# The root of a group norm, taken with tokens on partitions instead of across the free axis

### What is the reference?

```python
def ssd_mixer(u, w_in, conv_w, conv_b, dt_bias, a_log, d_skip, norm_w, w_out, h0, conv0):
    n, l, _ = u.shape
    z, xbc, dt_raw = split_sizes(u @ w_in, SSD_SPLITS)
    xbc, conv_new = causal_conv(xbc, conv0, conv_w, conv_b)
    xbc = jax.nn.silu(xbc)
    ...
    y, h_new = ssd_scan(xs, dt, a, bm, cm, h0g)
    y = y + d_skip.astype(jnp.float32).reshape(SSD_GROUPS, SSD_HEADS_PER_GROUP, 1) * xs.astype(jnp.float32)
    y = y.reshape(n, l, SSD_D_INNER) * jax.nn.silu(z.astype(jnp.float32))
    yg = y.reshape(n, l, SSD_GROUPS, SSD_D_INNER // SSD_GROUPS)
    yg = yg * lax.rsqrt(jnp.mean(yg * yg, axis=-1, keepdims=True) + NORM_EPS)
    y = (yg.reshape(n, l, SSD_D_INNER) * norm_w.astype(jnp.float32)).astype(u.dtype)
    h_new = h_new.reshape(n, SSD_HEADS, SSD_HEAD_DIM, SSD_STATE).astype(h0.dtype)
    return y @ w_out, h_new, conv_new
```

### What was edited?

SUM is one item instead of two: five products with the squares of 128 tokens as weights and one column of ones moving, which leave the sums of 544 tokens as 128x5 numbers, tokens on partitions. VectorE scales and inverts these, and ScalarE takes the root (RT) and writes five diagonal matrices, the identity scaled by a column of roots. In a new item BR, of two halves, products of ones with the diagonals spread the roots over all partitions, 512 and 32 tokens; ScalarE copies them to `var`, and the normalizing instructions read it as before. The list has three items in the banks per group, where it had two, and FN comes two slots later.

```diff
--- before.py
+++ after.py
@@ -1973,7 +1973,8 @@
 SCAN_AT = (24, 58, 92, 131)
 SCAN_LEN = (34, 34, 34, 34)
 GATE_AT = ((55, 56, 61, 63), (93, 96, 99, 103), (134, 136, 141, 143), (158, 160, 162, 163))
-FINISH = [(-0.5, ("ZA",)), (2, ("SUM", 0)), (3.1, ("SUM", 1)), (4.5, ("FN", 0)), (5.01, ("FN", 1)), (8.1, ("YS", 0)), (11.1, ("YS", 1))]
+FINISH = [(-0.5, ("ZA",)), (2, ("SUM",)), (3.1, ("RT",)), (5.1, ("BR", 0)), (5.2, ("BR", 1)), (6.5, ("FN", 0)), (7.01, ("FN", 1)),
+          (8.1, ("YS", 0)), (11.1, ("YS", 1))]
 FINISH_AT = (65, 105, 144, 175)
 PAR_AT = (1, 12, 50, 86)
 
@@ -2020,7 +2021,7 @@
 SSD_EVENTS = ssd_events()
 SLOTS = SSD_EVENTS[-1][0] + 1
 BANKED = ("PAR", "DT", "TD", "NW", "AC", "AT", "AS", "CB", "BT", "CS", "BS", "HT", "TB", "TX", "X", "YD", "OS", "ST", "HN", "YO",
-          "FS", "SUM")
+          "FS", "SUM", "BR")
 RING = [(item, e) for _, item, e in SSD_EVENTS if item[0] in BANKED]
 BANKS = 3
 
@@ -2110,6 +2111,9 @@
         tmp = m.sb("tmp", [P, GW])
         own_te = m.sb("own_te", [NS, HG, NB])
         var = m.sb("var", [P, TOK])
+        root = m.sb("root", [P, TT])
+        root_diag = m.sb("root_diag", [P, LAST, P])
+        root_diag_s = m.sb("root_diag_s", [NS, NS])
 
 
         spare = y[:, 1].rearrange("p j t -> p (j t)")
@@ -2151,6 +2155,7 @@
         final_ready, final_stored = s("final_ready"), s("final_stored")
         gated, squares, z_summed, var_ready, inv_ready, rstd_ready, normed, y_stored = \
             s("gated"), s("squares"), s("z_summed"), s("var_ready"), s("inv_ready"), s("rstd_ready"), s("normed"), s("y_stored")
+        placed, spread = s("placed"), s("spread")
         block = ctx.enter_context(nc.Block())
         span = [slice(c * P, c * P + ROWS[c]) for c in range(TT)]
 
@@ -2210,7 +2215,7 @@
                 "YD": lambda: (diag_ready, n + 1), "OS": lambda: (off_ready, 4 * e + 1),
                 "YO": lambda: (off_ready, 4 * e + k), "ST": lambda: (state_ready, 4 * e + k),
                 "HN": lambda: (h0_new, 8 * e + k + 1), "FS": lambda: (final_ready, e + 1),
-                "SUM": lambda: (var_ready, 2 * e + k + 1),
+                "SUM": lambda: (var_ready, e + 1), "BR": lambda: (spread, 2 * e + k + 1),
             }[what]()
 
 
@@ -2480,7 +2485,16 @@
                         last = turn(b[:, j * P:(j + 1) * P], state[:, j * P:(j + 1) * P], ident[:, :])
                 elif what == "SUM":
                     pe.wait_ge(z_summed, 3 * e + 3)
-                    last = pe.matmul(b[:, 0:HALF], ones[:, :], z[:, 0, k * HALF:(k + 1) * HALF], start=True, stop=True)
+                    for c in range(TT):
+                        last = pe.matmul(b[0:ROWS[c], c:c + 1], z[:, 0, span[c]], ones[:, 0:1], start=True, stop=True)
+                elif what == "BR":
+                    pe.wait_ge(placed, e + 1)
+                    if k == 0:
+                        for c in range(LAST):
+                            last = pe.matmul(b[:, span[c]], ones[:, :], root_diag[:, c, :], start=True, stop=True)
+                    else:
+                        hold(pe)
+                        last = pe.matmul(b[:, 0:NS], ones[0:NS, :], root_diag_s[:, :], start=True, stop=True)
                 last.then_inc(full[n % BANKS], 1)
 
             at = 0
@@ -2542,7 +2556,7 @@
             def z_out(i):
                 _, e, j = SSD_TILES[i]
                 if j == 0 and e:
-                    act.wait_ge(var_ready, 2 * e)
+                    act.wait_ge(var_ready, e)
                 act.activation(two(z[:, j, :]), halves(proj[:, i % PAIR]), ACT.Silu).then_inc(z_ready, 1)
 
             def tile(i):
@@ -2699,10 +2713,19 @@
                 elif what == "G":
                     act.wait_ge(gated, 4 * e + k + 1)
                     act.activation(z[:, k, :], y[:, e % 2, k], ACT.Square).then_inc(squares, 1)
-                elif what == "FN":
-                    x = var[:, k * HALF:(k + 1) * HALF]
-                    act.wait_ge(inv_ready, 2 * e + k + 1)
-                    act.activation(x, x, ACT.Sqrt).then_inc(rstd_ready, 1)
+                elif what == "RT":
+                    act.wait_ge(inv_ready, e + 1)
+                    act.activation(root[:, :], root[:, :], ACT.Sqrt).then_inc(rstd_ready, 1)
+                    act.wait_ge(rstd_ready, e + 1)
+                    for c in range(LAST):
+                        act.activation(root_diag[:, c, :], ident[:, :], ACT.Copy, scale=root[:, c:c + 1])
+                    act.activation(root_diag_s[:, :], ident[0:NS, 0:NS], ACT.Copy, scale=root[0:NS, LAST:TT]).then_inc(placed, 1)
+                elif what == "BR":
+                    filled(act, item, e)
+                    if e:
+                        act.wait_ge(normed, 8 * e)
+                    x = var[:, 0:SEQ] if k == 0 else var[:, SEQ:TOK]
+                    act.activation(x, bank(item, e)[:, 0:SEQ if k == 0 else NS], ACT.Copy).then_inc(spread, 1)
 
             act.wait_ge(w_in[(NRING - 1) % PAIR], 16 * ((NRING - 1) // PAIR - 1))
 
@@ -2765,6 +2788,7 @@
 
             dve.sem_inc(wlo_ready, PAIR)
             dve.memset(raw[:, :, :], 0.0).then_inc(zeroed, 1)
+            dve.memset(root[:, :], 1.0)
             dve.wait_ge(setup_act, 1)
             then(dve.tensor_tensor(wdlo[:, :, :], wd[:, :, :], wdhi[:, :, :].bitcast(F32), ALU.subtract))
             dve.memset(decay[:, 0], 0.0).then_inc(zeroed, 1)
@@ -2913,14 +2937,15 @@
                 elif what == "SUM":
                     filled(dve, item, e)
                     if e:
-                        dve.wait_ge(normed, 8 * e)
-                    x = var[:, k * HALF:(k + 1) * HALF]
-                    dve.tensor_scalar(x, bank(item, e)[:, 0:HALF], 1.0 / GW, EPS, ALU.mult, ALU.add).then_inc(var_ready, 1)
-                    dve.wait_ge(var_ready, 2 * e + k + 1)
-                    dve.reciprocal(x, x).then_inc(inv_ready, 1)
+                        dve.wait_ge(placed, e)
+                    b = bank(item, e)
+                    dve.tensor_scalar(root[:, 0:LAST], b[:, 0:LAST], 1.0 / GW, EPS, ALU.mult, ALU.add)
+                    dve.tensor_scalar(root[0:NS, LAST:TT], b[0:NS, LAST:TT], 1.0 / GW, EPS, ALU.mult, ALU.add).then_inc(var_ready, 1)
+                    dve.wait_ge(var_ready, e + 1)
+                    dve.reciprocal(root[:, :], root[:, :]).then_inc(inv_ready, 1)
                 elif what == "FN":
                     half = slice(k * HALF, (k + 1) * HALF)
-                    dve.wait_ge(rstd_ready, 2 * e + k + 1)
+                    dve.wait_ge(spread, 2 * e + k + 1)
                     dve.wait_ge(nw_ready, 1)
                     for j in range(4):
                         dve.scalar_tensor_tensor(out=y[:, e % 2, j, half], in0=y[:, e % 2, j, half],
```

### What did one profiled run look like?

One profiled execution on the slowest core, in us unless ns is written; L12 is line 12 of the kernel. 1 busy time (PEld: TensorE's weight loads), 2 busy tenths in 40 slices (PEclk: granted clock), 3 DMA queues, 4 the chain that ended last, 5 costly groups with the idle time before them and its releaser, 6 DMA issues. The chain is left out here.

```text
span 1359.4 us, 29024 instructions
## 1 busy us (share of the span) xinstructions
PE 1302.5 (96%) x11346; PEld 1251.2 (92%) x11346; DVE 793.3 (58%) x1545; ACT 629.4 (46%) x1410; POOL 481.4 (35%) x407
## 2 busy tenths in 40 slices
PE   5999999999999999999999999899998999999995
PEld 5999999999999999999999999798988988979995
DVE  4445454553565433644445256576979879696444
ACT  4334342443433433333335354476676766764432
POOL 0555432555333553334542232013325253161011
PEclk9999999999999999999999999999999999999998
DMA  6474433654425633448532273333544735634251
GB/s 192 124 230 127 105 97 102 199 141 105 112 76 177 189 97 85 125 124 258 131 102 75 62 230 104 115 96 113 171 149 129 214 95 175 205 108 119 70 175 66
DMA packets 313398, 182.47 MB, mean 134 GB/s; under 512 B 75232, under 2 KB 302256, under 8 KB 312880
## 3 DMA queue, kind: packets, MB, share of 16 engines
q1 hardware_dynamic: 313264, 180.64, 46.3%
HBM read 155.01 MB, written 46.41 MB: 148 GB/s over the span
## 5 line engine op out<-in xcount | busy, mean ns | idle before, releaser
L1867 POOL TENSOR_TENSOR wlo<-w,whi 128x1024 fp32r<-128x1024 f32 x95 | 228.2, 2402 | 421.6 <-ACT whi L1507 421.6
L1344 PE MATMUL at_proj<-uhi,whi 128*128 128x272 f32 x1536 | 334.4, 299 | 2.5 <-PEq L3021 1.9
L1344 PE MATMUL at_proj<-uhi,wlo 128*128 128x272 f32 x1536 | 318.4, 289 | 0.0
L1344 PE MATMUL at_proj<-ulo,whi 128*128 128x272 f32 x1536 | 318.2, 289 | 0.0
L1507 ACT ACTIVATE whi<-w 128x1024 fp32r<-128x1024 f32 x95 | 100.7, 1059 | 332.8 <-PE at_proj L1344 311.6
L1344 PEld LDWEIGHTS at_proj<-uhi,whi 128*128 128x128 f32 x1536 | 239.7, 190 | 5.9 <-issue 2.2
L1344 PEld LDWEIGHTS at_proj<-ulo,whi 128*128 128x128 f32 x1536 | 242.4, 189 | 0.0
L1344 PEld LDWEIGHTS at_proj<-uhi,wlo 128*128 128x128 f32 x1536 | 241.3, 190 | 0.0
L2352 PE MATMUL kept<-uhi,whi 128*128 128x272 f32 (+1 forms) x744 | 163.1, 300 | 2.7 <-DVE wlo L2752 1.8
L2352 PE MATMUL kept<-uhi,wlo 128*128 128x272 f32 (+1 forms) x744 | 154.6, 289 | 0.0
L2352 PE MATMUL kept<-ulo,whi 128*128 128x272 f32 (+1 forms) x744 | 154.5, 288 | 0.0
(11 more groups left out here) (367 smaller groups left out, 2353.2 us busy)
## 6 DMA issues: line engine op xcount, KB each, us to landing
w<-in_attn_w_in_dram SPq DMA_DIRECT2D x88, 512.0 KB, 4.2
w<-in_ssd_w_in_dram SPq DMA_DIRECT2D x38, 512.0 KB, 4.2
sd_h<-in_state_ssm_dram SPq DMA_DIRECT2D x16, 512.0 KB, 6.4
sd_bc<-acs_p SPq DMA_DIRECT2D x16, 512.0 KB, 5.1
out_s_ssm_dram<-sd_h SPq DMA_DIRECT2D x16, 512.0 KB, 3.3
w<-in_ssd_w_out_dram SPq DMA_DIRECT2D x16, 512.0 KB, 3.6
at_k_cache<-in_cache_kv_w_dram SPq DMA_DIRECT2D x384, 16.0 KB, 2.7
at_v_cache<-in_cache_kv_w_dram SPq DMA_DIRECT2D x24, 256.0 KB, 3.8
```

The costliest lines, as they stand in the source:

```text
L1344: last = pe.matmul(proj[:, r, h, 0:HALF], a[:, r, kk * P:(kk + 1) * P], b[:, kk, h * HALF:(h + 1) * HALF], start=(kk == 0 and a is whi and ...
L1867: pool.tensor_tensor(wlo[:, r], w[:, r], whi[:, r].bitcast(F32), ALU.subtract).then_inc(wlo_ready, 1)
```

### What were the times without the change?

| what | before |
|---|---|
| median of 3 runs | 1361.55 us |
| profiled execution: its time, its span | 1361.18 us, 1359.4 us |
| TensorE busy, weight loads | 1302.5 us (96%), 1251.2 us (92%) |
| VectorE busy | 793.3 us (58%) |
| ScalarE busy | 629.4 us (46%) |
| GpSimd busy | 481.4 us (35%) |
| mean granted TensorE clock | 0.992 |

### What happened to the run time?

The edit cost 0.53% of the run time.

The changed kernel takes 1369.03 us in the median of 5 runs (1366.0 to 1371.72), beside 1361.55 us for the kernel before (5 runs): ratio 1.0053, 95% interval 1.0039 to 1.0067. By this ratio it is slower by about 7.2 us. One execution of 4480.06 us, among twelve of the first experiment with the normalizing at its old place, is left out of that experiment's ratio. The profiled execution has a time of 1367.5 us and a span of 1365.7 us (before: 1361.18 and 1359.4).

A forecast was written before the change was run, and what follows sets the result against it. It took TensorE, busy 96% of the span, as the bound: 5 us of added products against some 4.5 us of waits given back by VectorE's 17 us relief made a draw, 1361.5 us, between 1355 and 1367.5.

The forecast's parts named there:

- a draw: Whole kernel: 5 us of added TensorE cost against some 4.5 us of waits given back; within 0.3% had chance 0.44.
- the added products cost 5 us on TensorE: TensorE, norms of four groups: 2.6 us added against 1.35 us removed, 1.25 us more a group, 5 us in all.
- VectorE is relieved of 17 us: VectorE, four groups: scalings and reciprocals of 4.56 us a group become three five-column instructions of 0.4 us, about 17 us less.
- that relief gives back 4.5 us of TensorE's waits: TensorE in the scan stage: half of 8.8 us of waits for VectorE or what it delays goes, some 4.5 us.
- listed waits: TensorE's three longest sorts of waits between 1000 and 1300 us: 4.2, 3.1 and 1.5 us, 8.8 us in all.
- 1.35: TensorE, per group: the four removed 128x272 instructions at a mean of 0.34 us, 1.35 us saved.
- 2.6 us forecast for a group: TensorE, per group: twenty added instructions at 0.13 us each, the price of a 128x128 product with changing weights, 2.6 us.
- The forecast's strongest way to the slow side: ScalarE runs late; spreading products wait 1 to 2 us for diagonals in each group; about 1367 us; slower by over 0.3%: 0.29.
- it had room: ScalarE: it can take the new root, diagonals and evictions, by estimate 2.3 us a group, for 0.84 us of roots given up.

The follow-up runs named there:

- the first experiment with the normalizing at its old place: Changed kernel with normalizing back at 4.5 and 5.01, reading the roots of the group before (`var` doubled): 1364.57 us beside 1360.81, ratio 1.0028.

### Why was the prediction wrong?

It forecast a draw, 1361.5 us, from three steps: the added products cost 5 us on TensorE, VectorE is relieved of 17 us, and that relief gives back 4.5 us of TensorE's waits. The kernel took 1369.03 us, outside the range of 1355 to 1367.5.

- **The main cause.** TensorE, which sets the end, got some 6 us of products more, and VectorE's relief, which should have paid for most of them, paid for none, because the normalizing had moved two slots later in a list that all engines follow in order. In the stretch from before the first group's norm to the first product of the next phase TensorE was busy 273.18 us before and 282.49 us after, and stood still 13.99 us before and 13.85 us after. With VectorE's relief alone (the reciprocals of the kernel before cut from 272 columns to 5) it stood still 10.84 us, and the kernel took 1357.24 us beside 1362.01. In the changed kernel with the normalizing put back at its old place (it then reads the roots of the group before, and waits for none of its own) the time was 1364.57 us beside 1360.81: 3.4 of the 7.2 us gone. The rest goes with the products: there TensorE was busy 6.12 us longer than in the kernel before, with one half-clock stretch in each, and stood still only 1.79 us less.

- **The failed step: the relief gives back half of the listed waits, 4.5 us, against the products' 5 us.** It failed because the sum took the change's parts as independent and set the new place of the normalizing at nothing, without a reason. The diff shows the places, 4.5 and 5.01 before and 6.5 and 7.01 after. The prediction read from the waits how long TensorE waits, and did not ask what the eight normalizing instructions (3.46 us of VectorE before, 5.21 us after) would stand in front of at the new place. They stand in front of the decay exponents that follow the first group's norm. Counted from the start of the stretch, the product that waits behind these starts at 39.22 us in the kernel before, at 41.99 us in the changed one, and at 38.74 us with the normalizing put back. (The wait's length, 1.48 us before and 2.84 after, proves less: with products added alone it was 2.80 us, and the product started at 39.19.) In all, the waits gave back 0.14 us in place of 4.5.

- **The price of the relief was met partly by luck.** Alone it was worth 4.5 us by the ratio (2.7 to 6.3), as forecast. But the forecast was half of 8.8 us of listed waits, 4.2 of them for ScalarE's `sd_state_rows`, and with the relief alone these stayed at 4.2 us, while those for `sd_h` went from 3.1 to 0.4 us. And the run took 11.38 us off VectorE; the change takes 15.19 in the stretch, where 17 were forecast.

- **Moving the old normalizing later** in the kernel before made it 6.7 us slower (1368.29 us). That is not the price of the place alone: the square root sat in the same list items and went late with it, and VectorE stood still 9.6 us for the late roots.

- **The products: a term of the right sign, mis-sized.** 1.25 us a group was forecast; 1.63 came. It is cleanest in the fourth group, where nothing waits. The timeline of TensorE in the changed kernel:

```profile
1273.59 1.10 PE L2489 MATMUL sd_small<-early_ones,sd_z 128*128 128x1 f32 x10
1274.62 0.52 PE L2357 MATMUL kept<-uhi,whi 128*128 128x272 f32 x2
...
1279.24 1.05 PE L2494 MATMUL sd_small<-sd_root_diag,early_ones 128*128 128x128 f32 x8
1280.22 0.40 PE L2497 MATMUL sd_small<-sd_root_diag_s,early_ones 32*128 32x32 f32 x2
1280.56 0.52 PE L2357 MATMUL kept<-uhi,whi 128*128 128x272 f32 x2
```

  From start to start the two items take 1.03 and 1.32 us, and the projection pair behind each is stretched by 0.1 us: 2.55 us. The items of before, in the kernel before:

```profile
1267.32 0.62 PE L2483 MATMUL sd_small<-sd_z,early_ones 128*128 128x272 f32 x2
1267.58 0.61 PE L2352 MATMUL kept<-uhi,whi 128*128 128x272 f32 x2
```

  That is 0.26 us to the next start and 0.20 us in the stretched pair, twice: 0.92 us, where the prediction took 1.35 from the group's busy time, in which overlapping instructions are told longer than the place that they take up. The difference, four times, is 6.5 us (the 6.12 us above are the busy time of another run). The added instructions themselves were priced well (2.6 us forecast for a group).

- **A term that the sum did not have: the clock.** Two of the changed kernel's waits, of 2.84 and 2.52 us, are each followed by a stretch at half the clock that loses 1.7 us more. The kernel before has one such stretch between 1004 and 1291 us, the changed one three in its corresponding stretch: 3.4 us. With 6.5 us of products and -0.1 us of waiting this makes 9.8 us, where the stretch grew by 9.17 us. The Trainium skill, page "TensorE: Matmul & The Clock Gate", section "Part 1: The HAM clock gate", says that the half-rate clock is the array's default and that sustained activity releases it; the trace agrees, with a granted clock of 0.50 from 1046 to 1048 us, soon after the wait that ended at 1044.9 us, 0.66 in the next two microseconds of work, and 1.00 after them. That the change costs clock over the whole kernel is not shown: the two profiled executions have mean granted clocks of 0.992 before and 0.993 after, and the executions on record lie between 0.989 and 0.994 for the kernel before and between 0.988 and 0.993 for the changed one.

- **The forecast's strongest way to the slow side** was a wait of 1 to 2 us for the diagonals at the spreading products of every group, and 1367 us. It came in one group of four, with 2.5 us, and the profile names VectorE's state update, which holds the bank, as the last to arrive; the last diagonal ended only 0.3 us ahead of it (1222.80 and 1223.10 us). This was not the carrier of the loss: with that wait down to 1.0 us, and the normalizing at its old place, the time did not move (1363.96 us, beside 1364.57 with the wait).

- **ScalarE.** That it had room held on the average (46 to 47% busy), and the forecast's 2.3 us of new ScalarE work a group was near: in the third group the root took 0.21 us, the diagonals 1.28 and 0.30, the two evictions 0.76, 2.55 us in all. One diagonal takes 0.387 us, 0.1 us less when they follow one another. The Trainium skill, page "ScalarE: Activation LUTs", section "What ACT_TABLE_LOAD costs", gives 186 ns plus 0.833 ns an element, and 93 ns for each per-partition pointer operand; with the scale read from the roots that is an estimate of 386 ns for 128 elements, and the trace has 387.

What stays open: how the remaining 3 us, with the normalizing at its old place, divide between products that no wait absorbs, half-clock stretches, the third item in the banks of each group and ScalarE's added work. No run took the last two away. Half-clock stretches lie elsewhere in each trace: with the normalizing at its old place, at 1220 to 1224 us; with the spreading also one slot later, at 1024 to 1032 and 1108 to 1114 us.

### What carries over to other kernels?

In a list that every engine follows in order, a change has a price for where its items land, apart from what they cost: ask of each moved item what stands behind it on its engine, and who waits for that. Putting the normalizing back by two slots, so that it waited for no roots of its own, gave back 3.4 of 7.2 us here. Judge a delay by when the waiting instruction starts, not by how long it waits. Take the price of an added or removed TensorE instruction from start to start in a dense stretch, not from a group's busy time, and don't add a gain in waits to a price in work when both live on the same waits: the added products alone cost 1.8 us (0 to 3.7) for 5.34 us of busy time, and the waits for `sd_h` that they shortened, from 3.1 to 0.8 us, are those that the relief alone shortened to 0.4.

### What did the runs show of the hardware?

- Whether a half-clock stretch follows a wait was not settled by the wait's length: the same wait of 1.90 us was followed by one in the changed kernel (it ended at 1024.19 us) and by none in the run with the normalizing at its old place (1025.84 us). Five executions of the changed kernel show mean granted clocks of 0.993 down to 0.988 beside times of 1366.0 to 1371.72 us, so much of the spread between executions of one kernel goes with the clock.
- Moving one column costs TensorE nearly as much as moving 128: the ten instructions of five products with one column take up 1.03 us, eight with 128 columns 0.98 us (both from start to start). The loads of new weights beside the ten took 1.14 us, so the saving in columns seems to be paid in these; no run separates the two.
- The same eight instructions of VectorE took longer beside GpSimd: the eight decay exponents behind the first group's norm took 3.84 us in the kernel before, while GpSimd was adding and multiplying tiles for 2.2 us of it, and 2.13 us in the changed one, where GpSimd was idle; the eight normalizing instructions took 5.21 us in the changed kernel, with GpSimd busy for 2.4 us of it, and 3.39 us in the kernel before with its normalizing and root moved later, with GpSimd idle.
